# Copying the turned keys of the short context jobs with ScalarE instead of VectorE, and one group of affine steps one job later

## The diff under test

The turned keys of a context job (N of 256) among jobs 0 to 44 are copied by ScalarE, in job n+3, behind that job's sigmoid; 13 jobs are so (26, 27, 29, 30, ... 42, 44). The other copies stay on VectorE. TensorE waits for the one or the other by `turned`. The affine steps of the own blocks (p of 5 to 7) move one job later on ScalarE, while the products on VectorE that they read stay where they were. Context and pre blocks keep their affine jobs.

```diff
--- before.py
+++ after.py
@@ -61,7 +61,7 @@
             d_x0 d_x1 d_x2 d_x3 d_x4 d_x5 d_x6 d_x7 d_pa0 d_pa1 d_pa2 d_pa3 d_pa4 d_pa5 d_pa6 d_pa7 d_zb
             d_wh0 d_wh1 d_wc0 d_wc1 d_wo0 d_wo1 d_wo2 d_wo3 d_xr0 d_xr1 d_xr2 d_out0 d_out1 d_out2 d_kF d_kG
             g_const g_ones v_lb a_lb a_c a_cs a_si p_cb v_nb v_md v_gv v_gx v_sq a_sqx p_sq a_ln a_rstd p_ada v_mu a_ev v_ev
-            p_z a_sg p_v a_vt g_f v_E g_cy v_kh p_kT v_kt p_P v_S p_ga v_gp v_dg v_gate
+            p_z a_sg p_v a_vt g_f v_E g_cy v_kh p_kT v_kt a_kt p_P v_S p_ga v_gp v_dg v_gate
             p_gt p_g p_z0 p_z1 p_q p_h p_v2 p_cg p_one p_bg p_PF p_PG p_AT p_o p_out
             a_sgt a_sgg a_s0 a_s1 a_ln2 a_hs a_sq a_v a_rF a_rG a_ep a_en a_rl a_rs a_fsq a_fh a_fln a_frs
             v_k v_q v_hl v_c1 v_c2 v_t3 v_fin v_UF v_UG v_m v_am v_sc2 v_mr v_sF v_sG v_u v_yt v_yr v_ot
@@ -129,6 +129,7 @@
         rs_job = {p: sq_jobs[p][KD - 1] + 1 for p in sq_jobs}
         ma_jobs = {1: [6, 6, 6, 6, 6, 6, 7, 7], 2: [12, 12, 13, 13, 14, 14, 15, 15], 3: [16, 16, 17, 17, 18, 18, 19, 19], 4: [20, 20, 21, 21, 22, 22, 23, 23],
                    5: [25, 25, 26, 27, 28, 28, 29, 30], 6: [32, 33, 34, 34, 35, 36, 37, 37], 7: [39, 40, 41, 42, 43, 43, 44, 45]}
+        af_jobs = {p: [n + (p >= 5) for n in ma_jobs[p]] for p in ma_jobs}
         cx_order = [6, 7, 1, 3, 5]
         cx_jobs = [1, 2, 3, 4, 8, 9, 10, 11, 13, 14]
 
@@ -174,6 +175,15 @@
 
         def carries(n):
             return sum(jobs[i][4] < NBP for i in range(n + 1))
+
+        def by_act(n):
+            return jobs[n][3] < 512 and n < NJ - 3
+
+        def turned(e, n):
+            if by_act(n):
+                e.wait_ge(S["a_kt"], sum(by_act(i) for i in range(n + 1)))
+            else:
+                e.wait_ge(S["v_kt"], sum(not by_act(i) for i in range(n + 1)))
 
         def consts_pool(e):
             def step(inst):
@@ -252,14 +262,14 @@
             tb = pb[3][:, :].bitcast(BF16)
             e.wait_ge(S["v_kh"], n + 1)
             if n > 0:
-                e.wait_ge(S["v_kt"], n)
+                turned(e, n - 1)
             for i in range(N // 128):
                 tr = e.transpose(out=tb[:, i * 128:(i + 1) * 128], in_=khat[n % 3][:, i * 128:(i + 1) * 128], identity=ident_b[:])
             tr.then_inc(S["p_kT"], 1)
 
         def outer(e, n):
             h, d, hT, N, k, own = jobs[n]
-            e.wait_ge(S["v_kt"], n + 1)
+            turned(e, n)
             e.wait_ge(S["a_vt"], vidx(n) + 1)
             if d == 1 and h == 4:
                 e.wait_ge(S["a_ln"], NPREP)
@@ -387,6 +397,12 @@
                     if jobs[n - 2][4] < NBP:
                         e.wait_ge(S["g_cy"], carries(n - 2))
                 e.activation(out=sgp[n % 2][:, 0:N], in_=pb[n % 2][:, 0:N], func=AF.Sigmoid, scale=-1.0).then_inc(S["a_sg"], 1)
+                if n >= 3 and by_act(n - 3):
+                    N3 = jobs[n - 3][3]
+                    e.wait_ge(S["p_kT"], n - 2)
+                    e.wait_ge(S["p_P"], n - 4)
+                    e.activation(out=kts[(n - 3) % 2][:, 0:N3 // 128, :], in_=pb[3][:, :].bitcast(BF16)[:, 0:N3].rearrange("p (a b) -> p a b", b=128),
+                                 func=AF.Copy).then_inc(S["a_kt"], 1)
                 for p, j in at_job(sq_jobs, n):
                     squares(p, j)
                 if own:
@@ -395,7 +411,7 @@
                     if i >= 3:
                         e.wait_ge(S["p_P"], last_job(i - 3) + 1)
                     e.activation(out=vt[i % 3][:, 0:N // 128, :], in_=pb[2][:, 0:N].rearrange("p (a b) -> p a b", b=128), func=AF.Copy).then_inc(S["a_vt"], 1)
-                for p, j in at_job(ma_jobs, n):
+                for p, j in at_job(af_jobs, n):
                     affine(p, j)
                 for p in rs_job:
                     if rs_job[p] == n + 1:
@@ -484,7 +500,7 @@
             e.tensor_scalar(out=noml[:], in0=oml[:], scalar1=-1.0, scalar2=None, op0=ALU.mult).then_inc(S["v_lb"], 1)
             e.wait_ge(S["g_ones"], 5)
             for n in range(NJ):
-                if n >= 3:
+                if n >= 3 and not by_act(n - 3):
                     keys_copy(n - 3)
                 if n >= 1:
                     scan(n - 1)
```

## What the kernel has to compute

```python
def hgrn_prep(p_hg, lb_f, lb_b):
    q, i, zf, zb = [p_hg[..., j * HG_WIDTH:(j + 1) * HG_WIDTH].astype(jnp.float32) for j in range(4)]
    f_f = lb_f + (1.0 - lb_f) * jax.nn.sigmoid(zf)
    f_b = lb_b + (1.0 - lb_b) * jax.nn.sigmoid(zb)
    ...

def chunk_scan(q, k, v, logf, s0):
    ...
        S_new = jnp.exp(b_last)[..., None] * S + jnp.einsum(
            'bhsk,bhsv->bhkv', kc * jnp.exp(b_last[:, :, None, :] - bcum), vc)
    ...

def reference(x, c, ctx, c_ctx, norm_w, w_ada, b_ada, w_in, hg_lb_logits, hg_onorm_w,
              conv_w, w_out, final_norm_w):
        ...
        h = rmsnorm(x, norm_w[l]) * (1.0 + scale[:, None]) + shift[:, None]
        hc = rmsnorm(xc, norm_w[l]) * (1.0 + scale_c) + shift_c
        ...
        oc, s_f, s_b = bidir_scan(qc, kcf, kcb, vc, gcf, gcb, s0, s0)
        q, v, kf, gf, kb, gb = hgrn_prep(p[..., :HG_COLS], lb_f, lb_b)
        o, _, _ = bidir_scan(q, kf, kb, v, gf, gb, s_f, s_b)
        ...
```

## Baseline

| | |
|---|---|
| time, median of 3 runs | 929.39 us (929.07 to 929.49) |
| the profiled execution: its time, its span on the slowest core | 930.98 us, 929.9 us (cores 923.0 to 929.9) |
| TensorE busy over the span | 873.3 us, 94% |
| VectorE, ScalarE, GpSimd busy | 668.9 us (72%), 543.4 us (58%), 376.9 us (41%) |
| jobs 26 to 47 | about 173 to 250 us of the span |

### Its profile

The page is one execution under the profiler, slowest core; times in us unless marked ns, Lnnn a source line. Parts: engine busy times, 40 slices in busy tenths (PEclk is TensorE's granted clock), DMA queues, the critical chain, the costliest instruction groups (busy, mean ns, idle before and its releaser), DMA issues.

```text
span 929.9 us, 21848 instructions; the slowest of 8 cores (923.0 to 929.9 us)
## 1 busy us (share of the span) xinstructions
PE 873.3 (94%) x6439; PEld 512.8 (55%) x6548; DVE 668.9 (72%) x1274; ACT 543.4 (58%) x918; POOL 376.9 (41%) x563
## 2 busy tenths in 40 slices
PE   6887999878989999999999999999999999999996
PEld 3764667665645555555555555555555555544443
DVE  0765888777796888888777777777777777655534
ACT  4326688876676566666656666666666656422222
POOL 1121333222334355355455455455455445343442
PEclk9999999999999999999999999999999999999998
DMA  8798569531311143143153143143143334435342
GB/s 250 227 174 205 156 146 202 121 92 48 137 41 68 23 75 53 24 74 53 24 75 53 24 75 53 24 74 53 24 75 53 69 63 78 129 98 163 137 159 113
DMA packets 62997, 87.99 MB, mean 95 GB/s; under 512 B 37537, under 2 KB 37537, under 8 KB 61857
## 3 DMA queue, kind: packets, MB, share of 16 engines
q1 hardware_dynamic: 48066, 57.22, 21.2%
q0 software_dynamic: 14816, 29.36, 19.2%
HBM read 99.15 MB, written 8.39 MB: 116 GB/s over the span
## 4 chain that ended last, share of the span: by engine, by line
PE 65%; DMA 7%; ACT 7%; issue 7%; DVE 6%; POOL 6%; SPq 1%; DVEq 0%; ACTq 0%; POOLq 0%
PE pb L703 45%; PE pb L710 6%; PE pb L327 4%; DMA s_wpa<-w_pa 4%; PE pb L317 4%; DMA s_wzb<-w_ss 3%; POOL s_wh L1401 3%; ACT s_hT_own L988 2%; PE pb L744 1%; POOL s_hT_own L1401 1%; DVE s_Ep L456 1%; POOL s_fp L528 1%; PE pb L280 1%; DVE s_xt L408 1%; DVE s_wh L1227 1%
## 5 line engine op out<-in xcount | busy, mean ns | idle before, releaser
L703 PE MATMUL pb<-s_hT_own,s_wh 128*128 128x512 bf16 x994 | 234.8, 379 | 4.5 <-DVE s_u L1199 1.8
L703 PE MATMUL pb<-s_hT_own,s_wc 128*128 128x512 bf16 x1017 | 235.6, 379 | 2.0
L703 PEld LDWEIGHTS pb<-s_hT_own,s_wc 128*128 128x128 bf16 x1024 | 98.4, 98 | 110.1 <-issue 2.0
L703 PEld LDWEIGHTS pb<-s_hT_own,s_wh 128*128 128x128 bf16 x1024 | 97.4, 98 | 110.2 <-issue 4.3
L1347 POOL TENSOR_TENSOR s_ymixT<-s_acc,s_cgt 128x512 bf16<-128x512 f32 x32 | 40.7, 1273 | 209.0 <-DVE s_acc L1170 209.0
L528 POOL TENSOR_SCALAR s_fp<-s_sgp,s_noml 128x512 f32<-128x512 f32 (+1 forms) x48 | 42.2, 880 | 141.2 <-ACT s_sgp L389 131.3
L937 ACT ACTIVATE s_sg<-pb 128x512 f32<-128x512 f32 x64 | 38.2, 597 | 88.3 <-PE pb L703 88.3
L924 ACT ACT_TABLE_LOAD x32 | 41.1, 1283 | 67.8 <-PE pb L703 67.7
L317 PE MATMUL pb<-s_hTp,s_wpa 128*128 128x512 bf16 x230 | 62.7, 396 | 9.7 <-ACT s_hTp L364 3.5
L1067 DVE SCALAR_TENSOR_TENSOR s_UG<-s_UG,s_rG,pb 128x128 f32<-128x128 f32 x120 | 41.6, 346 | 40.1 <-POOL s_SpG L1335 27.1
L1053 DVE SCALAR_TENSOR_TENSOR s_UF<-s_UF,s_rF,pb 128x128 f32<-128x128 f32 x120 | 41.7, 347 | 38.3 <-POOL s_SpF L1322 21.2
(11 more groups left out here) (185 smaller groups left out, 1679.7 us busy)
## 6 DMA issues: line engine op xcount, KB each, us to landing
s_wh<-w_hd POOLq DMA_DIRECT2D x8, 1280.0 KB, 9.9
s_xt<-x_pre SPq DMA_DIRECT2D x16, 512.0 KB, 10.5
s_wc<-w_cv POOLq DMA_DIRECT2D x8, 1024.0 KB, 8.7
s_xt<-x_own SPq DMA_DIRECT2D x16, 512.0 KB, 4.3
s_hT_own<-x_res SPq DMA_DIRECT2D x11, 512.0 KB, 3.7
out<-s_wc SPq DMA_DIRECT2D x10, 512.0 KB, 2.8
s_ymixT<-w_ga SPq DMA_DIRECT2D x8, 512.0 KB, 6.1
s_wpa<-w_pa POOLq DMA_DIRECT2D x7, 512.0 KB, 21.0
```

The costliest lines, as they stand in the source:

```text
L703: mm = e.matmul(bank[:, :], lhsT=w[:, j, :], rhs=hT_own[:, b, j, :], start=(j == 0), stop=(j == KD - 1))
```

## A guess before measuring

TensorE's gaps in jobs 26 to 47 were taken to move the main stage's start. Losses of 1.2 + 2.5 + 3.2 + 1.5 = 8.4 us, less about 3, gave 5.5 us slower: 935.0 us, range 928.0 to 939.5.

## On the chip

The kernel now needs 1.4% more time.

The changed kernel took 942.61 us (median of 5 runs) against 929.12 us for the kernel before (median of 5), which is slower by 1.4% (ratio 1.0141, interval 1.0128 to 1.0154). One of its five runs was slow, at 1077.33 us with one die at a lower granted clock, and every ratio here compares fast runs alone. The profiled execution took 944.03 us, and its slowest core spanned 943.0 us. The loss arises ahead of the main stage. The first matmul of the main stage (line 703 before, line 719 after) started at 243.8 us before and starts at 256.7 us now, 12.9 us later; the last one of that line reading s_wh moved from 795.6 to 808.3 us, 12.7 us.

A forecast was written before the change was run, and what follows sets the result against it.

The forecast's parts named there:

- the copy behind z and sigmoid: Outer products of seven backward jobs: each waits about 1.0 us for ScalarE, 7 us in place of most of 5.8.
- the forward jobs: Forward jobs, where ScalarE runs late behind an affine step: some 0.5 us more each, 2.5 us in all.
- rstds: Outer products behind two rstds: 3.5 us at job 29, some 0.3 given back; then about 4 us, perhaps 2.5 swallowed.
- 3 us of credit for stalls that ScalarE no longer has and for squares that come earlier: Jobs 26 to 47: ScalarE's removed stalls and earlier squares take about 3 us off the loss.
- The rival: ScalarE's 13.0 us of stalls set the pace, rstds delays fill existing gaps: gains about 4 us, 925.5; chance of faster 0.20.

## Looking back

### Why the prediction was right in direction and too small in size

The main cause of the 13.5 us: the change put a piece that TensorE waits for into ScalarE's in-order program, behind a sigmoid that itself waits for TensorE's z, and in two places behind rstds with its two table loads. With the copies moved and nothing else changed the kernel took 942.2 us, the whole loss. Moving the same 13 copies ahead of the sigmoid brought the time from 942.6 to 932.0 us; giving back to VectorE the five that come due behind rstds brought it to 932.9 us; with every key copy back on VectorE and twelve copies of about the same length on ScalarE that nobody waits for, the kernel took 930.4 us. The two parts overlap, since the first also takes 1.6 us off each of the long waits, and so they don't add up to the loss. The gains of 10.6 and 9.7 us are those of each edit by itself.

- **Right: the copy behind z and sigmoid.** It was said that in a backward job the outer product follows z at once, so that it would wait some 1.0 us in each of seven. The trace shows six such waits of 1.11 to 1.28 us, 7.1 us together; the seventh is the long one of 5.07 us behind the second rstds.
- **Too large: the forward jobs.** 0.5 us each, 2.5 us in all, was said; the trace has 0.23 us five times, 1.2 us.
- **Right in place, short in size: rstds.** Behind the Ln and Exp of two of the own blocks, waits of 3.5 and about 4 us were foreseen at the outer products of jobs 29 and 36, less 0.3 and 2.5 us that other waits would give back. They measured 4.08 and 5.07 us. In the profiled execution before, neither outer product stood. What later waits gave back can't be told from the other waits that went.
- **The step that failed: no term for the clock.** The sum had waits alone. While TensorE stood 4.08 us the granted clock fell to 0.50, its lower level of 1.2 GHz, and was back at 1.00 only some 9 us later; behind the wait of 5.07 us it fell again. Matmuls at the lower level cost 3.05 and 2.55 us more than the same ones at full clock, where the kernel before paid about 1.3 us for its one fall: some 4.3 us that the sum did not hold. The Trainium skill, "TensorE: Matmul & The Clock Gate", section "Part 1: The HAM clock gate (the "warmup" mystery)", has two levels, 1.2 and 2.4 GHz, set by how busy the array has been; the 0.50 and 1.00 of this trace agree.
- **Wrong in its source: 3 us of credit for stalls that ScalarE no longer has and for squares that come earlier.** The 13.0 us that ScalarE stood for products of VectorE did go, and so did the 5.2 us that TensorE stood for squares. But the shift of the affine steps, made to this end, gained little or nothing: alone it gave 927.2 us, ratio 0.9988 (0.9974 to 1.0002), since TensorE then stood longer at the outer products (9.1 us instead of 5.8 us). With the copies moved and the affine steps left in place the kernel took 942.2 us, as with both, and ScalarE's waits for products had fallen to 4.3 us and TensorE's for squares to 1.3 us without any shift.
- **Left out: the work itself.** Twelve idle copies of 0.41 us on ScalarE cost about 3 us by the ratios, though the engine had been only some 70% busy in that stretch. The prediction counted the copies only as a wait of TensorE. These 3 us need not stand on top of the rest: they showed as late squares and slow clock, and in the changed kernel TensorE doesn't stand for squares at all.
- **The rival did not hold.** It was said that ScalarE's stalls might set the pace and the kernel end at 925.5 us. No execution with key copies on ScalarE behind the sigmoid came under 932 us.

Added up, the waits were nearly right. The new ones at the outer products were put at 7 + 2.5 + 3.5 + 4 = 17.0 us and measured 7.1 + 1.2 + 4.08 + 5.07 = 17.4 us; net of those that went, the waits grew by 6.3 us where 5.5 us had been predicted (its terms give 8.4 - 3 = 5.4). That they come so close is partly luck, as the forward jobs were put 1.3 us too large and rstds 1.6 us too small. What is missing is the slow clock, some 4.3 us, and about 2 us more ahead of the main stage for which the listed waits have no row. What was not tried is to hold the clock up through the long waits; its share is read from rows, not from a run.

### What to carry to other kernels

A piece of work given to a less busy engine takes on that engine's place in line: ask what stands ahead of it there, whether any of that waits for the engine that waits for the piece, and what rare long item (here two table loads, Ln and Exp) will at times stand ahead. If it must move, put it ahead of the wait that it doesn't need. A single wait of some 4 us on TensorE is to be priced with the slow matmuls behind it, and an idle time taken away from an engine is not a gain by its total: here 13.0 us of ScalarE's waits went, and the time fell by 0.3% at most.

### What was not expected of the hardware

The clock also fell without one long gap. With the five copies given back, TensorE stood 1.49 us ahead of 222.79 us and 1.53 us ahead of 225.81 us, with about 1.5 us of work between, and the clock was at 0.50 from 225 to 230 us, while a single wait of 1.98 us ahead of 195.29 us left it at 1.00 through the stretch behind it:

```profile
195.00:200.00 5.00, 4.71 (x53) 1.00 0.01 3
...
225.00:230.00 5.00, 4.19 (x16) 0.50 0.00 0
```

So the longest wait alone doesn't tell whether the clock falls.

A switch of ScalarE's table cost 1.28 us for the load and nothing more that can be seen: Exp ended at 197.96 us, the load began at 197.98 us, and the sigmoid at 199.27 us. The load's length agrees with the Trainium skill, "ScalarE: Activation LUTs", section "What ACT_TABLE_LOAD costs", which has about 1283 ns for it; the drain of about 1380 ns that the section adds to each switch is not seen in these rows, and the measurement decides.
